# Neighbourhood attention: where and when the keys are turned, and which engine queue awaits the gate stores

**Profile.** How to read it: one execution, slowest core, us unless ns; L and a number is a source line. 1 busy time by engine, 2 the same in 40 slices (tenths; PEclk the granted TensorE clock), 3 DMA queues, 4 the chain that set the end, 5 groups by cost and what they waited for, 6 DMA issues and landing times. The chain is left out here.

```text
span 1553.2 us, 25386 instructions; the slowest of 8 cores (1540.6 to 1553.2 us)
## 1 busy us (share of the span) xinstructions
PE 1353.8 (87%) x10308; PEld 1236.6 (80%) x10308; DVE 754.9 (49%) x1454; ACT 579.2 (37%) x1073; POOL 273.0 (18%) x313
## 2 busy tenths in 40 slices
PE   3797999996878988777889999999998896586998
PEld 1596999995556666477789999999998896466996
DVE  3714741122445534666674545456336552473447
ACT  3425230111444423244443333335444432343446
POOL 0001432101000001232221111111334122230110
PEclk9897999997989989989899999999999898798999
DMA  9421354554566789823223232325555344574882
GB/s 296 137 81 36 116 187 142 174 184 140 182 204 226 249 249 293 256 90 115 81 82 92 75 92 79 92 75 172 162 156 141 121 140 149 137 233 176 259 291 88
DMA packets 97572, 242.69 MB, mean 156 GB/s; under 512 B 7696, under 2 KB 45744, under 8 KB 97328
## 3 DMA queue, kind: packets, MB, share of 16 engines
q1 hardware_dynamic: 67536, 180.99, 37.9%
q10 hardware_dynamic: 22880, 34.08, 7.0%
q0 software_dynamic: 7040, 25.99, 4.9%
HBM read 216.88 MB, written 24.16 MB: 155 GB/s over the span
## 5 line engine op out<-in xcount | busy, mean ns | idle before, releaser
L2313 PE MATMUL body_ps<-body_region,body_w_hi 128*128 128x388 f32 (+1 forms) x2496 | 525.5, 317 | 16.9 <-DVE body_w_lo L2426 6.1
L2313 PEld LDWEIGHTS body_ps<-body_region,body_w_hi 128*128 128x128 f32 x2496 | 408.4, 193 | 21.0 <-ACT late L2400 5.6
L2313 PE MATMUL body_ps<-body_region,body_w_lo 128*128 128x388 f32 (+1 forms) x1248 | 346.4, 315 | 0.0
L2313 PEld LDWEIGHTS body_ps<-body_region,body_w_lo 128*128 128x128 f32 x1248 | 220.8, 193 | 0.0
L2426 DVE TENSOR_TENSOR body_w_lo<-late,body_w_hi 128x1024 fp32r<-128x1024 f32 (+1 forms) x124 | 151.3, 1222 | 95.4 <-ACT body_w_hi L2335 95.1
L1099 PE MATMUL proj_ps<-proj_mem 128*128 128x256 f32 x1440 | 177.5, 287 | 4.9 <-DVE kv_rows L1244 3.2
L1099 PEld LDWEIGHTS proj_ps<-proj_mem 128*128 128x128 f32 x1440 | 177.1, 196 | 5.8 <-ACT kv_rows L994 3.9
L2335 ACT ACTIVATE body_w_hi<-late 128x1024 fp32r<-128x1024 f32 (+1 forms) x124 | 127.4, 1028 | 87.4 <-PE body_ps L2313 72.0
L2540 DVE SCALAR_TENSOR_TENSOR y_rows<-body_ps,pcol,y_rows 128x387 f32<-128x387 f32 (+1 forms) x176 | 87.1, 547 | 136.6 <-ACT y_rows L2406 136.0
L1041 PE MATMUL proj_ps<-proj_mem 128*128 128x256 f32 (+2 forms) x696 | 116.5, 330 | 8.4 <-DVE proj_mem L1144 8.4
L1041 PEld LDWEIGHTS proj_ps<-proj_mem 128*128 128x128 f32 x696 | 108.9, 192 | 15.4 <-issue 8.6
(11 more groups left out here) (316 smaller groups left out, 1836.0 us busy)
## 6 DMA issues: line engine op xcount, KB each, us to landing
late<-in_w_up SPq DMA_DIRECT2D x52, 512.0 KB, 3.8
ring<-in_w_up SPq DMA_DIRECT2D x44, 512.0 KB, 5.4
na_w_mod<-in_w_mod ACTq DMA_DIRECT2D x12, 1536.0 KB, 9.4
late<-in_w_dn SPq DMA_DIRECT2D x32, 512.0 KB, 4.2
gla_w_mod<-in_w_mod ACTq DMA_DIRECT2D x9, 1536.0 KB, 13.2
proj_raw_mem<-in_w_p SPq DMA_DIRECT2D x25, 512.0 KB, 4.3
ring<-in_w_dn SPq DMA_DIRECT2D x22, 512.0 KB, 5.5
late<-in_w_o SPq DMA_DIRECT2D x16, 512.0 KB, 3.6
```

The costliest lines, as they stand in the source:

```text
L2313: m = pe.matmul(at(j, s), wt[n % CUTS][:, w], h[s][:, K, :], start=(K == 0 and i == 0), stop=(K == kt - 1 and i == 2))
```

**Timings so far.**

| | before |
|---|---|
| median of 3 runs | 1554.95 us |
| profiled execution, its own time | 1554.97 us |
| span of the slowest core (core 1) | 1553.2 us |
| spans of the 8 cores | 1540.6 to 1553.2 us |
| PE busy | 1353.8 us, 87% |
| PEld busy | 1236.6 us, 80% |
| DVE busy | 754.9 us, 49% |
| ACT busy | 579.2 us, 37% |
| POOL busy | 273.0 us, 18% |
| mean granted TensorE clock, core 1 | 0.937 of full speed |

**Task.**

```python
def neighbourhood_attention(q, k, v, k_ctx, v_ctx, rpb):
    ...
    s_lat = jnp.einsum('brqhd,brkhd->bhrqk', qg, kg).astype(jnp.float32) * scale + bias[None]
    s_ctx = jnp.einsum('brqhd,bchd->bhrqc', qg, k_ctx).astype(jnp.float32) * scale
    p_lat, p_ctx = joint_softmax([s_lat, s_ctx])
    o = (jnp.einsum('bhrqk,brkhd->brqhd', p_lat.astype(v.dtype), vg)
         + jnp.einsum('bhrqc,bchd->brqhd', p_ctx.astype(v.dtype), v_ctx))
    return o.reshape(B, S, H * d)
```

**Patch.** The keys of groups 0 and 1 are still turned in three rounds, but the rounds of one group use three different PSUM places (`ps_y` and the two halves of `ps_p`), so that no round of group 0 waits for another. Group 1 follows right behind the scores of pair 0, instead of in pair 4. The keys of groups 2 and 3 are turned in five pieces of two tiles, one piece in each of the pairs 6 to 10 and 12 to 16, through the second half of `ps_o`. The first query group is split into its parts ahead of the keys, no longer behind them. The wait for the gate stores moves from the end of the projection's block into the attention's SyncE queue, behind the loads of the next queries and ahead of the loads of modulation weights and bias.

```diff
-        gate_stored, early_zero = sem("gate_stored"), sem("early_zero")
+        gate_stored, early_zero = net.gate_stored, sem("early_zero")
...
                     if kind[j] == "gate":
                         store(sp, j)
-                sp.wait_ge(gate_stored, 16 * (VW // P))
...
-        keys_at = {TILES * g - 2: g for g in range(1, GROUPS)}
-        K_GROUPS = [(t, min(t + 4, len(v_tiles))) for t in range(0, len(v_tiles), 4)]
+        FOURS = [(t, min(t + 4, len(v_tiles))) for t in range(0, len(v_tiles), 4)]
+        TWOS = [(t, min(t + 2, len(v_tiles))) for t in range(0, len(v_tiles), 2)]
+        pieces = [(g, n, a, b) for g in range(GROUPS) for n, (a, b) in enumerate(FOURS if g < 2 else TWOS)]
+        keys_until = [sum(x <= g for x, _, _, _ in pieces) for g in range(GROUPS)]
+        piece_at = {TILES * (g - 1) + n: i for i, (g, n, _, _) in enumerate(pieces) if g >= 2}
+        free_now = [ps_y, ps_p[:, 0:512], ps_p[:, 512:1024]]
+        key_place = lambda i: free_now[pieces[i][1]] if pieces[i][0] < 2 else ps_o[:, 2 * P:4 * P]
+        early = [range(0, keys_until[0]), range(keys_until[0], keys_until[1])]
...
                 load(1)
+                sp.wait_ge(net.gate_stored, 16 * (VW // P))
                 load_first_mod(0)
                 load_bias(1)
                 load_first_mod(1)
...
-                def keys_turned(g, p):
-                    for n, (a, b) in enumerate(K_GROUPS):
-                        N = g * len(K_GROUPS) + n
-                        if N:
-                            pe.wait_ge(k_lo_s, N)
-                        if p:
-                            pe.wait_ge(mod_copied, mods_before(p))
-                            pe.wait_ge(mod_added, mods_before(p))
-                        for t in range(a, b):
-                            m = pe.transpose(ps_y[:, (t - a) * P:(t - a + 1) * P], kv[:, t, g * P:(g + 1) * P], const(net, "ident"))
-                        m.then_inc(k_tr, 1)
+                def keys_turned(i):
+                    g, n, a, b = pieces[i]
+                    if g == 1:
+                        pe.wait_ge(k_lo_s, n + 1)
+                    elif g >= 2:
+                        pe.wait_ge(normed, TILES * (g - 1) + n - 1)
+                        pe.wait_ge(k_lo_s, i)
+                    for t in range(a, b):
+                        m = pe.transpose(key_place(i)[:, (t - a) * P:(t - a + 1) * P], kv[:, t, g * P:(g + 1) * P], const(net, "ident"))
+                    m.then_inc(k_tr, 1)
...
 (transpose of the probabilities)
+                    else:
+                        pe.wait_ge(k_lo_s, keys_until[1])
...
 (output)
+                    if p + 1 in piece_at:
+                        pe.wait_ge(k_lo_s, piece_at[p + 1] + 1)
...
-                keys_turned(0, 0)
+                for i in early[0]:
+                    keys_turned(i)
                 for p in range(PAIRS + 2):
                     if p < PAIRS:
                         score(p)
+                    if p == 0:
+                        for i in early[1]:
+                            keys_turned(i)
...
-                    if p in keys_at:
-                        keys_turned(keys_at[p], p)
+                    if p in piece_at:
+                        keys_turned(piece_at[p])
                     for n in mods_at(p):
-                        pe.wait_ge(k_lo_s, len(K_GROUPS) * (1 + sum(x <= p for x in keys_at)))
...
 (ScalarE; VectorE has the same order, with keys_low)
-                keys_high(0)
                 q_loaded(act, 0)
                 act.activation(q_hi[0][:], q[0], ACT.Copy).then_inc(first_hi, 1)
+                for i in early[0]:
+                    keys_high(i)
                 for p in range(PAIRS + 2):
                     if 1 <= p <= PAIRS:
                         copy_b(2 * p - 2)
                     if p < PAIRS:
                         exponentials(2 * p)
                         exponentials(2 * p + 1)
+                    if p == 0:
+                        for i in early[1]:
+                            keys_high(i)
                     if p >= 2:
                         copy_scale(p - 2)
                     if 1 <= p <= PAIRS:
                         copy_b(2 * p - 1)
-                    if p in keys_at:
-                        keys_high(keys_at[p])
+                    if p in piece_at:
+                        keys_high(piece_at[p])
```

More of the change, by code:

```diff
@@ L1534, in score @@
                         pe.wait_ge(parted, SPLITS * (group(p) + 1))
-                        pe.wait_ge(k_lo_s, len(K_GROUPS) * (group(p) + 1))
+                        pe.wait_ge(k_lo_s, keys_until[group(p)])
                     if p:
@@ L1604, in _, with keys_high @@
             def _(act):
[L1605 to L1610, removed]
+                def keys_high(i):
+                    g, _, a, b = pieces[i]
+                    act.wait_ge(k_tr, i + 1)
+                    if g >= 2:
+                        act.wait_ge(scores, TILES * (g - 1))
+                    act.activation(k_hi[g % 2][:, a * P:b * P], key_place(i)[:, 0:(b - a) * P], ACT.Copy).then_inc(k_hi_s, 1)
                 def exponentials(u):
@@ L1692, in mod_sums, with keys_low @@
                     mod_sum(net, dve, mod_place(n, ps_y), mod_at(n)).then_inc(mod_added, 1)
[L1694 to L1700, removed]
+                def keys_low(i):
+                    g, _, a, b = pieces[i]
+                    dve.wait_ge(k_hi_s, i + 1)
+                    here = slice(a * P, b * P)
+                    dve.tensor_tensor(k_lo[g % 2][:, here], key_place(i)[:, 0:(b - a) * P], k_hi[g % 2][:, here].bitcast(F32),
+                                      ALU.subtract).then_inc(k_lo_s, 1)
                 dve.wait_ge(first_hi, 1)
                 dve.tensor_tensor(q_lo[0][:], q[0], q_hi[0][:].bitcast(F32), ALU.subtract).then_inc(parted, SPLITS)
+                for i in early[0]:
+                    keys_low(i)
                 dve.wait_ge(zeros, 1)
@@ L1715, in _ @@
                         copy_a(2 * p - 1)
-                    if p in keys_at:
-                        keys_low(keys_at[p])
+                    if p in piece_at:
+                        keys_low(piece_at[p])
                 dve.wait_ge(mod_added, MOD_NA)
@@ L2932, in trunk @@
         net.hid_stored = [ctx.enter_context(nc.semaphore(f"hid_stored{r}")) for r in range(2)]
+        net.gate_stored = ctx.enter_context(nc.semaphore("gate_stored"))
         net.x2_stored = ctx.enter_context(nc.semaphore("x2_stored"))
```

**After the run.** Run time went down by 1.0%.

The changed kernel took 1540.38 us (median of 4 runs, 1537.88 to 1542.30). Its ratio to the kernel before is 0.9895, with a 95% interval from 0.9861 to 0.993, so the gain is about 16 us (11 to 22). A second series gave a ratio of 0.9935 (0.991 to 0.996), a gain of about 10 us (6 to 14). Some executions of every kernel are granted a lower clock on the cores of one die and take longer; the ratios leave them out.

What follows compares the result with a forecast made beforehand. The prediction took TensorE (PE) to pace the attention's pairs, almost without a gap except at the start and three turns of keys. Its terms, 2.6 + 3.6 + 7.3 + 10.6 - 2.5 = 21.6 us, gave 1533.3 us, range 1526 to 1542.

Steps and rivals of the forecast that it cites:

- the price of turning the keys in pieces: Groups 2 and 3: five pieces of two transposes per group, with the normalisation waits, cost some 2.5 us together.
- the wait for weights: Attention's first modulation weights: issued only 1.5 us sooner but wanted 6 us sooner, later loads packed closer; 2.5 us given back.
- The start: First transpose to first score: 8.0 us becomes about 4.4 us with three places and query parts first, 3.6 us less.
- Group 1's keys behind the first scores: Group 1's turn moved from pair 4 behind pair 0's scores costs perhaps 0.5 us there; 7.3 us less overall.
- The wait for the gate stores: Attention's start: everything waited for the last gate store, PE idle 4.72 us; without that wait about 2.6 us go.
- The way to the other side: Pieces each hold PE about 2 us, weights late in most pairs, lower clock behind: 1556 us; slower by over 1%: 0.01.
- groups 2 and 3, turns gone, pieces added: In the attention, each 7.8 us turn becomes five pieces costing some 2.5 us: 5.3 us less twice, 10.6 us.

**Why the gain came, and why it was smaller than predicted.**

The prediction put the gain at 21.6 us (1533 us); the kernel gained about 16 us (1540.38 us, ratio 0.9895, 0.9861 to 0.993), and in a second series about 10 us. The direction and the place were right, and two terms of the sum were mis-sized: the price of turning the keys in pieces, and the wait for weights. Stage times here are means of the 8 cores of one profiled execution, where no core is named; a pair is one of the 24 steps of the attention, and a piece the turning of two of a group's ten key tiles.

**The main cause of the gain: three serial turns of the keys are gone from the attention's pairs.** Each was a chain of three rounds TensorE, ScalarE, VectorE through one PSUM place, with TensorE idle for most of it: on core 1, before the change, it was busy for 1.95 of the 5.8 us from the first transpose of the turn in pair 4 to the product behind it. Pair 4 with the one behind it fell from 18.5 to 10.8 us, pairs 10 and 11 from 16.7 to 9.4, pairs 16 and 17 from 16.1 to 9.3: 21.9 us in all, with the two pieces that now stand in pairs 10 and 16 counted in; the forecast had 7.8 us for each turn. With the last two turns put back alone, pairs 10 and 11 returned to 16.7 us and pairs 16 and 17 to 16.2. The first turn was not put back by itself; that its 7.7 us have the same cause rests on its timeline and on its likeness to the two others.

**The start was right.** From the first turn to the first score it took 3.6 us in place of 8.0 on core 1, where 3.6 us less was forecast and 4.4 came; in the mean of the cores it was 4.1 us less. Group 1's keys behind the first scores lengthened pairs 0 and 1 by 0.2 us, where 0.5 was forecast: TensorE waits for the softmax of the first pair there anyway, on core 1 3.54 us before the change and 1.23 us after it.

**The step that failed first: the cost of the pieces.** The prediction charged 2.5 us for five pieces. The four pieces in pairs 12 to 15 cost 5.1 us (24.6 to 29.7 us); with the pieces of both groups left out, these pairs took 24.6 us again. Pairs 14 and 15 show the plain price, 0.5 and 0.8 us. Pair 13 cost 1.2 us and pair 12 2.6 us. The two pairs ahead of it are context pairs with two key blocks per head in place of seven, so TensorE already waits 1.47 us for copied probabilities, and ScalarE makes the exponentials ahead of the copy that the normalisation needs. On core 1 the piece then waits 0.85 us more, and the product of modulation weights behind it takes 2.74 us in place of 1.47. The granted clock in the stretch of that product was 0.50, the level of 1.2 GHz; before the change it was 1.00 there, the level of 2.4 GHz. Group 2's pieces show the same: behind the piece of pair 6 the scores of pair 7 ran at a granted clock of 0.51 on core 1, and the pair took 8.45 us there; five cores took 8.45 to 8.88 us, the other three 7.35 us. The prediction had seen this very effect behind the old turns, and took it off for them, but did not ask whether a piece put behind an existing wait would bring it back. It also assumed that TensorE runs almost without a gap outside the start and the turns, while in the attention before the change core 1 waited 8.4 us in all, in ten waits of up to 1.5 us, for copied probabilities. With the two groups' turns as before and all else changed, pairs 6 to 17 took 7.1 us longer, some 1.5 us of them in waits for weights; the 5.6 us that are left, not 10.6 us, are what the pieces are worth by themselves.

**The second: weights that arrive late.** The prediction charged 2.5 us. Pairs 2 and 3 grew by 6.9 us, of which pairs 8 and 9 gave back about 3 us that they had waited for weights before. The prediction looked at the first load, which came in time, and not at the second. It read 15.3 us as the landing of the first, but that is the median of the two: on core 1 before the change the first took 10.4 us and the second 20.2 us, which left the second 4.0 us to spare. Counted from the last projection matmul, the second load was issued as late as before, since SyncE still awaits the gate stores ahead of it, but was wanted 6 us sooner; it was queued behind 2.5 MB of bias that nobody needs before pair 6; and it took 24.8 us to land. In the mean of the cores its landing went from 21.2 to 23.4 us. The trace shows what lay beside it: the first product came sooner, so ScalarE issued the third weight load 12 us ahead of the second's landing on core 1, where it had been 1 us. No run tried that by itself. With the second weight load put ahead of the bias, pairs 2 and 3 took 6.9 and 5.5 us as before the change, and the attention took 157.6 us in place of 165.0. The Trainium skill, page "DMA: Bandwidth & Descriptors", section "Queues, rings and completion order", says that each DMA engine takes the descriptors of one queue in ring order and goes round between the queues. The traces agree: on core 1 swapping two issues of the same queue brought the second load's landing from 24.8 to 15.8 us, and the third weight load, issued by ScalarE at 383.60 on its own queue, was under way while the second was still awaited, with the DMA engines 0.99 busy from 389.0 to 395.9 us.

**The wait for the gate stores: right in its own size, no gain in the traces' sum.** The gap from the start of the last projection matmul to the first turn of keys fell from 4.5 to 2.0 us, as forecast. (The 2.8 us that the forecast took for the last store's landing are a median too; on core 1 that store took 3.3 us.) But whatever brings TensorE sooner to late weights is lost there. With the wait put back alone, gap and attention together took 164.6 us, against 167.0 and 170.3 us in two runs of the changed kernel. With the weights ahead of the bias as well, putting it back cost 4.3 us. By end times this stays open: the ratio with the wait put back alone was 0.9943 (0.9902 to 0.9984), which overlaps with both series of the changed kernel.

**The forecast terms beside the measured ones:**

| | forecast | measured |
|---|---|---|
| gap after the projection | -2.6 | -2.5 |
| first turn to first score | -3.6 | -4.1 |
| group 1, pairs 0 and 1 with 4 and 5 | -7.3 | -7.5 |
| groups 2 and 3, turns gone, pieces added | -10.6 | about -5.5 (-14.2 for the turns, +8.7 for the pieces) |
| waits for weights | +2.5 | about +3.8 (+6.9 in pairs 2 and 3, -3.1 in pairs 8 and 9) |
| sum | -21.6 | -15.8 (-15.7 from gap and attention as a whole) |

The 8.7 us are 5.1 us of pairs 12 to 15 and 3.6 us of pairs 6 to 9, the latter against the times that pairs 8 and 9 took where no weights were awaited (6.89 and 5.48 us on core 2 before the change).

**The way to the other side** that the prediction named had the right two ingredients, pieces that hold TensorE and late weights, at too high a price. The clock behind the attention did not fall: in the first layer's long stretch of matmuls core 1 was granted 0.95 before and after, and the stretch took 639.2 and 638.9 us in the mean of the cores.

**What stays open.** The waits for weights in pair 2 differ from core to core and run to run (6.9 to 17.4 us for the pair on one core or another, in two traces of the changed kernel), and with them the gain. Why the clock falls behind a piece on some cores and not on others is not settled either. A piece without the wait for the normalisation was not tried in this place: it shares a PSUM bank with the output that ScalarE and VectorE are reading. The Trainium skill, page "PSUM — Partial Sum Buffer", section "PSUM bank collisions raise a hardware error", states that two engines on one bank and quadrant at once are an error even where their bytes differ; no run here shows it.

**What to carry to other kernels.**

When a stage is made shorter at its front, list every transfer that it waits for later, with issue, landing and the new time of need, not only the first one, and order the queue by need. When work is split into pieces and slotted between other work, price each slot by itself: a slot behind an existing wait of TensorE can cost its own wait and the slower clock of what follows. Here that was 2.6 us for 0.66 us of transposes. And where a row gives a median over several transfers, ask for them one by one.

**What the runs showed of the hardware.**

All of this is from core 1. After 6.92 us without work, a product of 16 matmuls took 2.74 us. After a wait of 2.85 us, in the kernel with the wait for the gate stores put back, the same product took 1.47 us at a granted clock of 1.00. But the clock also fell where no single wait was long: in pair 12 of the changed kernel, with TensorE idle for 1.47 and 0.85 us and short bursts of work between, the product took 2.74 us at 0.50. Over the wait from 389.0 to 395.9 us, with no matmul at all, the granted clock was still 0.83 on average; over the 9.1 us behind it, with TensorE busy throughout, it was 0.75. Part of the price of such a wait is paid by the work that follows it.
